# Expert rows through two rings of twelve buffers, in place of eight for u and sixteen for v

## What was changed

Both rings have twelve buffers; four buffers that held v rows hold u rows. The buffer of a row follows from its running number over all groups, `i = g * 16 + s`, in place of its number in the group, and the counts that are waited for follow from it. Before the first group, twelve u rows, twelve v rows and the last four u rows of group 0 are issued, in place of eight, sixteen and eight; the last four v rows of group 0 come in the loop.

```diff
-URING, VRING = 8, TOPK
+URING, VRING = 12, 12
...
         Ub = [slabs[:, D * i:D * i + D] for i in range(2 * SLOTS)
-              if i // 2 != slab_no[("pq", 0)] % SLOTS] + [WS[:, D * i:D * i + D] for i in range(4)]
+              if i // 2 != slab_no[("pq", 0)] % SLOTS] + [WS[:, D * i:D * i + D] for i in range(4)] + \
+            [reg(3072 + D * i, D) for i in range(VRING, 16)]
...
                 for s in range(TOPK):
-                    dve.wait_ge(ld_u[s % URING], (g * 2 + (s // URING + 1)) * 16)
-                    dve.tensor_tensor_reduce(prod, Ub[s % URING], xn[:, t, :], 1.0, 0.0, ALU.mult, ALU.add,
+                    i = g * TOPK + s
+                    dve.wait_ge(ld_u[i % URING], (i // URING + 1) * 16)
+                    dve.tensor_tensor_reduce(prod, Ub[i % URING], xn[:, t, :], 1.0, 0.0, ALU.mult, ALU.add,
...
-                    pe.wait_ge(ld_v[s], (g + 1) * 16)
+                    i = g * TOPK + s
+                    pe.wait_ge(ld_v[i % VRING], (i // VRING + 1) * 16)
...
-            def u_row(g, t, s, first=False):
-                if not first or s >= URING:
-                    pool.wait_ge(dots, g * TOPK + (s - (URING - 1)))
-                gather(Ub[s % URING], peer_u, idx[t], s, ld_u[s % URING])
-
-            def v_row(g, t, s, first=False):
-                if not first:
-                    pool.wait_ge(v_summed, g * TOPK + (s - (VRING - 1)))
-                gather(Vb[s], peer_v, idx[t], s, ld_v[s])
+            def u_row(g, t, s):
+                i = g * TOPK + s
+                if i >= URING:
+                    pool.wait_ge(dots, i - (URING - 1))
+                gather(Ub[i % URING], peer_u, idx[t], s, ld_u[i % URING])
+
+            def v_row(g, t, s):
+                i = g * TOPK + s
+                if i >= VRING:
+                    pool.wait_ge(v_summed, i - (VRING - 1))
+                gather(Vb[i % VRING], peer_v, idx[t], s, ld_v[i % VRING])
...
-                        if not first or t:
+                        if not first or t or s >= VRING:
                             v_row(g, t, s)
```

More of the change, by code:

```diff
@@ L1737, in group @@
                 for s in range(TOPK):
-                    pe.wait_ge(ld_v[s], (g + 1) * 16)
+                    i = g * TOPK + s
+                    pe.wait_ge(ld_v[i % VRING], (i // VRING + 1) * 16)
                     pe.wait_ge(diag_done, g * TOPK + (s + 1))
                     for n in range(2):
-                        last = pe.matmul(ps[2 * (t % 2) + n][:, :], diag[s % DRING], Vb[s][:, 512 * n:512 * n + 512],
+                        last = pe.matmul(ps[2 * (t % 2) + n][:, :], diag[s % DRING], Vb[i % VRING][:, 512 * n:512 * n + 512],
                                          start=(s == 0), stop=(s == TOPK - 1))
@@ L1896, in _ @@
             for s in range(URING):
-                u_row(0, 0, s, first=True)
+                u_row(0, 0, s)
             for s in range(VRING):
-                v_row(0, 0, s, first=True)
+                v_row(0, 0, s)
             for s in range(URING, TOPK):
-                u_row(0, 0, s, first=True)
+                u_row(0, 0, s)
             head(0, first=True)
```

## The program it belongs to

```python
idx = jnp.take_along_axis(cand_i, pos, axis=-1)      # the 16 chosen experts
gate = jax.nn.softmax(top_s, axis=-1)
u = jnp.take(u_emb, idx, axis=0)
act = jax.nn.gelu(jnp.einsum('thkd,td->thk', u, xc).astype(jnp.float32))
vv = jnp.take(v_emb, idx, axis=0)
return jnp.einsum('thk,thkd->td', (gate * act).astype(vv.dtype), vv)
```

## The kernel as it stood

| | |
|---|---|
| time, median of three runs | 2203.01 us (2201.35 to 2203.57) |
| profiled execution: its own time, its span | 2198.42 us, 2196.6 us |
| PE busy | 1784.2 us (81%) |
| DVE busy | 1437.6 us (65%) |
| POOL busy | 1176.6 us (54%) |
| ACT busy | 564.8 us (26%) |
| loads by the gathers' queue | 537.99 MB |
| chain that ended last, by engine | PE 39%, POOL 24%, DVE 15%, issue 10%, DMA 8%, ACT 3% |

### Profiler output for the unedited kernel

The page is one execution under the profiler, slowest core; times in us unless marked ns, Lnnn a source line. Parts: engine busy times, 40 slices in busy tenths (PEclk is TensorE's granted clock), DMA queues, the critical chain, the costliest instruction groups (busy, mean ns, idle before and its releaser), DMA issues.

```text
span 2196.6 us, 19489 instructions
## 1 busy us (share of the span) xinstructions
PE 1784.2 (81%) x6055; PEld 964.5 (44%) x6055; DVE 1437.6 (65%) x2974; ACT 564.8 (26%) x1191; POOL 1176.6 (54%) x1173
## 2 busy tenths in 40 slices
PE   6778898999997954888779868868877877877687
PEld 6446435878984832333333323323323322332233
DVE  5497675344535277776787677677767767776764
ACT  2334543222433121221122122112212211221211
POOL 6980000000001046777777777777777777777774
PEclk9898899999999986999989989999999999999899
DMA  4311401324331058999999999999999999999997
GB/s 118 64 14 20 106 17 37 101 82 153 127 104 58 1 209 335 406 374 405 406 392 409 406 385 391 406 381 404 404 387 388 403 388 409 383 394 408 400 404 303
DMA packets 239392, 603.08 MB, mean 275 GB/s; under 512 B 38533, under 2 KB 105274, under 8 KB 239290
## 3 DMA queue, kind: packets, MB, share of 16 engines
q0 software_dynamic: 147840, 537.99, 62.6%
q1 hardware_dynamic: 91450, 63.85, 10.4%
HBM read 597.56 MB, written 2.10 MB: 273 GB/s over the span
## 4 chain that ended last, share of the span: by engine, by line
PE 39%; POOL 24%; DVE 15%; issue 10%; DMA 8%; ACT 3%; SPq 0%; DVEq 0%; ACTq 0%; POOLq 0%
PE bank L1467 20%; PE bank L1741 16%; POOL R L1868 11%; POOL WS L1868 6%; DMA WS<-in_peer_u,R 5%; POOL slabs L1868 4%; DMA R<-in_peer_v,R 2%; DVE R L943 2%; PE bank L1720 2%; DVE R L1376 1%; PE bank L1456 1%; POOL R L1774 1%; POOL WS L1774 1%; DVE R L1331 1%; DVE R L1334 1%
## 5 line engine op out<-in xcount | busy, mean ns | idle before, releaser
L1741 PE MATMUL bank<-R 128*128 128x512 f32 x2048 | 973.2, 623 | 253.4 <-ACT R L894 143.0
L1741 PEld LDWEIGHTS bank<-R 128*128 128x128 f32 x2048 | 386.3, 197 | 831.6 <-issue 561.6
L1868 POOL DMA_INDIRECT R<-in_peer_v,R x512 | 515.1, 1006 | 156.0 <-issue 138.3
L1376 DVE CUSTOM_DVE_ANT_0 R<-WS,XN 128x1024 f32<-128x1024 f32 x256 | 313.6, 1225 | 180.9 <-DMA WS<-in_peer_u,R 176.2
L1376 DVE CUSTOM_DVE_ANT_0 R<-slabs,XN 128x1024 f32<-128x1024 f32 x256 | 313.8, 1226 | 131.6 <-DMA slabs<-in_peer_u,R 121.1
L1868 POOL DMA_INDIRECT slabs<-in_peer_u,R x256 | 257.5, 1006 | 207.7 <-DVEq L1365 95.5
L1868 POOL DMA_INDIRECT WS<-in_peer_u,R x256 | 260.4, 1017 | 78.0 <-issue 78.0
L1864 POOL TENSOR_TENSOR FTr<-slabs,FTr 128x2048 fp32r<-128x2048 f32 x1 | 4.5, 4494 | 517.6 <-ACT FTr L625 517.6
L894 ACT ACTIVATE R<-cst,R 128x128 f32<-128x128 f32 x512 | 180.4, 394 | 340.4 <-PE bank L1741 338.6
L1467 PE MATMUL bank<-R 128*64 128x64 f32 (+7 forms) x724 | 179.2, 395 | 40.5 <-ACT R L681 20.2
L887 ACT ACTIVATE R<-R 128x16 f32<-128x16 f32 x32 | 6.9, 216 | 494.7 <-DVE R L1376 494.7
(11 more groups left out here) (209 smaller groups left out, 1883.9 us busy)
## 6 DMA issues: line engine op xcount, KB each, us to landing
slabs<-in_w_in SPq DMA_DIRECT2D x17, 512.0 KB, 5.1
slabs<-in_w_mem_kv SPq DMA_DIRECT2D x8, 1024.0 KB, 5.5
slabs<-in_w_peer_q SPq DMA_DIRECT2D x8, 1024.0 KB, 16.3
R<-in_peer_v,R POOLq DMA_INDIRECT x512, 6.5
slabs<-in_w_in SPq DMA_DIRECT2D x4, 1024.0 KB, 13.5
slabs<-in_w_ssm_glu SPq DMA_DIRECT2D x16, 256.0 KB, 3.1
slabs<-in_w_out SPq DMA_DIRECT2D x4, 1024.0 KB, 5.1
slabs<-in_w_mem_q SPq DMA_DIRECT2D x4, 1024.0 KB, 5.1
```

Source lines behind the costliest of these rows:

```text
L1376: dve.tensor_tensor_reduce(prod, Ub[s % URING], xn[:, t, :], 1.0, 0.0, ALU.mult, ALU.add, act_row[:, s:s + 1]).then_inc(dots, 1)
L1741: last = pe.matmul(ps[2 * (t % 2) + n][:, :], diag[s % DRING], Vb[s][:, 512 * n:512 * n + 512], start=(s == 0), stop=(s == TOPK - 1))
L1868: pool.indirect_dma_start(out=dst, out_offset=None, in_=table, in_offset=bass.IndirectOffsetOnAxis(ap=ix[:, s:s + 1], axis=0)).then_inc(si ...
```

## On the chip

The edit saved 1.0% of the run time.

| | before | after |
|---|---|---|
| time, median of six runs | 2201.03 us (2198.04 to 2203.57) | 2178.27 us (2176.53 to 2180.12) |
| profiled execution: its own time, its span | 2198.42 us, 2196.6 us | 2177.78 us, 2176.0 us |
| PE busy | 1784.2 us | 1785.1 us |
| DVE busy | 1437.6 us | 1437.9 us |
| POOL busy | 1176.6 us | 1175.9 us |

The ratio of after to before is 0.9898 (0.9885 to 0.9911): about 1.0% faster. No engine does less work.

What follows compares the result with a forecast made beforehand. GpSimd's in-order issue of 1,024 gathers was taken to pace the stage, loads close behind, so only its stops could be saved: 23 us in the heads plus 5 at the start, 28 less a little, giving 2176 us (2166 to 2192).

Steps and rivals of the forecast that it cites:

- 23 us from the pauses for the top-16 in the heads: Seven heads preparing a next one: GpSimd's u-row waits, averaging 3.6 us, vanish with twelve buffers; about 23 us.
- 5 us from the new order at the start: Group 0's last u row is issued four places earlier, so the top-16 behind it starts about 5 us earlier.
- a little for gathers that get slower as the loads queue: Deduction from the 28 us sum for slower gathers while the loads queue; no size given.
- the stop that was forecast: At the start, after 40 gathers: GpSimd's 10.45 us wait on a dot product, with the top-16 about 5 us earlier.
- the rows that the forecast used: GpSimd's waits from 840 us: eight on dot products costing 35.8 us, 33.4 us beyond the usual 0.30 each.
- The step by which the forecast emptied the heads: In the heads, the 4.08 us wait at 1276.81 moves four u rows later, about 10 us of issue.
- about 11 us to spare at twelve buffers: V ring, late group: thirteenth v row falls near 1284, first sum ends near 1273.3; no new wait expected.
- The strongest way to slower: Later sums make each of 31 groups wait 2 us for a v buffer: 62 against 28 gained, 2237 us; slower 0.05.
- one stop of 3.6 us on average in each of seven heads: Seven of eight u-ring waits, one per head preparing a next one, where VectorE is busy with the top-16.
- GpSimd paces this stage at 1.31 us a gather, with the loads close behind: From the first gather: 1,024 gathers at 1.02 plus 0.30 us, about 1,340 us; only GpSimd's standing still can be saved.

## Afterwards

### Why the prediction was right

**The main cause.** The kernel became 22.8 us faster (2201.03 to 2178.27) because GpSimd, which issues all gathers in order, no longer stands still on a full ring of u rows while VectorE finds the 16 best experts of a later group (its top-16) and reads no u row. Its stops on dot products fell from 34.5 us to 5.1 us beyond the usual 0.30 us before a gather. In five kernels with between 8 and 12 u buffers, the time from the first gather to the last less these stops was 1342.5 to 1343.7 us each time: there the stops are paid one for one.

**The sum.** Forecast were 23 us from the pauses for the top-16 in the heads (the eight parts that the stage works through in turn) and 5 us from the new order at the start, less a little for gathers that get slower as the loads queue: 2176 us, a gain of 27 us on the 2203.01 us of the first three runs of before. Measured in the traces, the later stops were worth 23.2 us (25.3 us of waits less seven times 0.30) and the start 6.2 us (5.0 from the stop that was forecast and 1.2 from one of 1.47 us at 836.66 us, ahead of the rows that the forecast used). The gathers did not get slower: all 1,024 together took GpSimd 1,033.0 us before and 1,032.1 us after. The queue was paid elsewhere: 3.7 us came back at the end, where the last landing on the chain takes 10.2 us in place of 6.5, as the median landing of v rows rose from 6.5 to 11.2 us. From the first gather on the kernel saved 26.3 us; the profiled execution of after reached that gather 5.75 us later, in code that the change leaves alone. Why it did was not tried. So it is the 26.3 us that the forecast's sum is held against. That 28 less a little met it is in part luck: the start brought 1.2 us more than forecast, and the queue cost more than the little.

**The two parts apart.** Changing only the order of the first gathers, with rings of 8 and 16, gave 2195.4 us against 2200.9 us: 5.5 us (by the interval 2 to 11), beside the 5 forecast. Nine u buffers with twelve for v gave 2188.0 us, with stops of 1.6 to 2.8 us left in the heads: the ninth buffer took about 2.5 us, one u row's issue, off three of the stops, and from none to all off the others. The step by which the forecast emptied the heads, a wait that moves four u rows later to a dot product long done, shows in the kernel after: the gather that needs the first dot product behind a top-16 starts at 1277.35 us, and that dot product ended at 1272.43.

**The price.** The v ring was forecast to have about 11 us to spare at twelve buffers. No v row waited over 0.3 us, and with the v ring alone cut to twelve the kernel took 2198.7 us, no different from before (ratio 0.9986, 0.9965 to 1.0007). The strongest way to slower, sums that begin so late that each group waits 2 us for a v buffer, did not happen.

**Where it was inexact.** The forecast put one stop of 3.6 us on average in each of seven heads. There were five of about 4.1 us, one of 2.8, one of 2.1 us soon after the start, and none in the last such head; the sum was right, since it was taken from the total of the waits, the places were not. These rows of before show it (start, length, [idle before <-releaser]):

```profile
890.75 1.81 POOL L1868 DMA_INDIRECT slabs<-in_peer_u,R  x1 [2.11 <-DVE R L1376]
...
934.97 1.81 POOL L1868 DMA_INDIRECT slabs<-in_peer_u,R  x1 [2.82 <-DVE R L1376]
...
1107.19 1.81 POOL L1868 DMA_INDIRECT slabs<-in_peer_u,R  x1 [4.07 <-DVE R L1376]
...
1795.32 1.81 POOL L1868 DMA_INDIRECT slabs<-in_peer_u,R  x1 [4.09 <-DVE R L1376]
```

Why the seventh head had none was not tried.

That GpSimd paces this stage at 1.31 us a gather, with the loads close behind, was true as arithmetic, but not as a property of GpSimd. Undisturbed, a gather takes it 0.94 + 0.30 us; the rest is mostly time in which a gather that starts inside a dot product waits for that dot product's end. With dot products cut to a quarter, the gathers fell to about 0.97 us and the time did not move (2176.3 us): GpSimd stopped on full rings for 35.5 us beyond the usual 0.30 us each, and the loads came at 408 GB/s, against 406 in the kernel after and 397 before (middle 900 us). So the twelve buffers bring the stage to the pace of its loads. With half the bytes and full dot products the kernel took 2198.3 us: then the held gathers set the pace, 87 us of holding in place of 56. Only with both taken away did it fall, to 2134.9 us.

### What to carry to other kernels

Where one in-order engine issues all transfers, size each ring for the longest pause of its own reader, and count it in rows issued during that pause plus the landing. Here 8 u buffers were too few, by about two rows for the pauses in the heads (an estimate: a stop of 4.1 us over 2.5 us for a u row; rings of 10 and 11 were not run), and 16 v buffers were at least four too many. Add up the waits for buffers on the issuing engine less its usual gap; that sum is the most to be had, and it is had in full only as long as the loads behind it still have room, which the GB/s in the profile show. Look at the landing times after such a change: they show the queue, and here the last one delayed the end by 3.7 us.

### What the runs showed of the hardware

A gather that GpSimd starts while VectorE is in a dot product of two tensors in SBUF (1.23 us) ends 0.81 to 0.83 us after that dot product, wherever in it the gather started: 488 of 511 such gathers of the kernel after do, and the median of those that start outside is 0.94 us. That is how a gather released by a dot product takes 1.81 us: the next dot product has just begun. The timeline of the kernel after shows it:

```profile
1271.20 1.23 DVE L1378 CUSTOM_DVE_ANT_0 R<-R,XN 128x1024 f32<-128x1024 f32 x1 [0.19 <-DVE H L1392]
1271.43 1.81 POOL L1871 DMA_INDIRECT WS<-in_peer_u,R  x1 [0.30 <-issue]
```

The dot product ends at 1272.43, the gather 0.81 us later, at 1273.24. The Trainium skill, "SBUF — State Buffer", section "Who interferes with whom", says that a VectorE instruction with two SBUF inputs contends with a GpSimd instruction that reads SBUF, and calls the ports that they share an exclusive lock. The trace agrees on GpSimd's side, for the issue of a gather, which reads its row numbers from SBUF. The same section reports a probe in which a `tensor_tensor` did not stall a DMA, and infers that the making of descriptors needs the write side of these ports, of which `tensor_tensor` takes only the read side; for this gather and this dot product the measurement shows a stall. That the ports are its cause, no run here shows.

Half the bytes can be slower: with 2 KB rows the loads ran at 201 GB/s, the median landing of v rows fell to 3.7 us, and yet the v gathers took 1.105 us each in place of 1.001, because each held gather was held longer: 0.17 us over 0.94 in the mean of 507 that started inside a dot product, in place of 0.11 in the mean of 511, and 279 of them were v gathers, in place of 233. Why they fell so was not tried. With whole rows no slice of the span shows more than 410 GB/s, in the kernel after as with short dot products. The Trainium skill, "DMA: Bandwidth & Descriptors", section "Where 436 GB/s comes from", puts the ceiling of the ports into SBUF at 435 GB/s, and says that for loads from HBM a limit of about 358 GB/s per core binds instead. The traces agree with the first, with 410 in the highest slice, and not with the second, on this one core: 406 GB/s over 900 us.
